# The even layer's sums of squares for the next norm: additions on GpSimd and one matmul behind the output projection

## The edit

The keys of the sums made inside L0, `("C0", 0)` and `("L0", 1)` to `("L0", 7)`, join the list PRE, so ScalarE's waits for a free slot of `sq` are on GpSimd's additions. GpSimd makes the seven additions of a tile behind its halo copy and ahead of its casts. TensorE's eight sum matmuls between `au` and `eo` are taken out, and one matmul is put behind `eo`, ahead of the convolution.

```diff
-PRE = [(ps, i) for ps in ("F0", "F1") for i in range(1, NT)] + [("L1", 0)] + [("FN", i) for i in range(NT)]
+PRE = [(ps, i) for ps in ("F0", "F1") for i in range(1, NT)] + [("L1", 0), ("C0", 0)] + [("L0", i) for i in range(1, NT)] + [("FN", i) for i in range(NT)]
...
             g.wait_ge(self.hsh_in.s, self.hsh_in[i])
             g.tensor_copy(self.hsh[:, :, 0:8, 1:4], self.hsh[:, :, 32:40, 0:3]).then_inc(G.up(("fill", i)))
+            self.pool_presum(g, ("L0", i + 1) if i + 1 < NT else ("C0", 0))
...
             self.group(pe, ("au", i, fc), "a", lambda dc: self.l0_wi[:, 3, dc, fc * 128:(fc + 1) * 128], lambda dc: xn[:, dc, :], 8)
-        self.pe_sums(pe, ("L0", i + 1) if i + 1 < NT else ("C0", 0), range(8))
         if i > 0:
             self.pe_even_out(pe, i - 1)
+        self.pe_presum(pe, ("L0", i + 1) if i + 1 < NT else ("C0", 0))
         pe.wait_ge(self.hsh_in.s, self.hsh_in[i])
         pe.wait_ge(G.s, G["fill", i])
```

## The program it belongs to

```python
def rmsnorm(x, g):
    xf = x.astype(jnp.float32)
    y = xf * lax.rsqrt(jnp.mean(xf * xf, axis=-1, keepdims=True) + EPS)
    return (y * g.astype(jnp.float32)).astype(x.dtype)
...
for i in range(DEPTH):                      # DEPTH = 2
    if i % 2 == 0:                          # the even layer
        hn = rmsnorm(x, e_norm[j])
        proj = hn @ e_w_in[j]               # 1024 -> 2048
        a_u, a_v, b_a, b_g = jnp.split(proj, ...)
        out_a = gmlp_spatial_gate(jax.nn.gelu(a_u), jax.nn.gelu(a_v), ...)
        out_b = conformer_conv(b_a, b_g, ...)   # gate, causal conv(31), layernorm, silu
        mix = jnp.concatenate([out_a, out_b], axis=-1) @ e_w_out[j]
    else:
        ...                                 # state-space layer
    x = x + mix
    x = x + cross_attention(rmsnorm(x, ca_norm[i]), ...)
    x = x + swiglu(rmsnorm(x, ffn_norm[i]), ...)
return rmsnorm(x, final_norm)
```

## The kernel as it stood

| | |
|---|---|
| time before, median of 3 (lowest to highest) | 3580.23 us (3571.88 to 3593.78) |
| span of the profiled execution, slowest core | 3570.9 us |
| TensorE matmul busy | 3228.9 us (90%) |
| VectorE busy | 1397.5 us (39%) |
| ScalarE busy | 1161.1 us (33%) |
| GpSimd busy | 441.6 us (12%) |
| share of TensorE in the chain that ended last | 75% |

### Its profile

One profiled execution on the slowest core, in us unless ns is written; L12 is line 12 of the kernel. 1 busy time (PEld: TensorE's weight loads), 2 busy tenths in 40 slices (PEclk: granted clock), 3 DMA queues, 4 the chain that ended last, 5 costly groups with the idle time before them and its releaser, 6 DMA issues.

```text
span 3570.9 us, 49478 instructions; the slowest of 8 cores (3527.4 to 3570.9 us)
## 1 busy us (share of the span) xinstructions
PE 3228.9 (90%) x17255; PEld 1595.6 (45%) x17255; DVE 1397.5 (39%) x2358; ACT 1161.1 (33%) x2281; POOL 441.6 (12%) x355
## 2 busy tenths in 40 slices
PE   2427999979999999999999889899999999999998
PEld 2213555544444444444444546554444444444443
DVE  2604454545642122221222667766632322223222
ACT  1234565545531211122112234365522232223221
POOL 2013011110000000000001123230001111101100
PEclk9758999989999999999999889899999999999999
DMA  7781333247753111011112545558570111011100
GB/s 143 147 215 33 93 87 101 81 124 180 193 138 81 36 48 48 18 36 42 48 48 87 153 127 166 183 175 215 154 183 1 48 48 48 1 48 48 48 10 39
DMA packets 149136, 331.94 MB, mean 93 GB/s; under 512 B 82464, under 2 KB 82720, under 8 KB 141600
## 3 DMA queue, kind: packets, MB, share of 16 engines
q1 hardware_dynamic: 141120, 252.72, 22.1%
q0 software_dynamic: 7776, 76.06, 11.4%
HBM read 256.91 MB, written 115.87 MB: 104 GB/s over the span
## 4 chain that ended last, share of the span: by engine, by line
PE 75%; DMA 9%; ACT 5%; SPq 3%; issue 3%; DVE 3%; POOL 1%; ACTq 0%; DVEq 0%; POOLq 0%
PE ps L588 68%; DMA scr_m<-stg 2%; PE ps L729 2%; ACT sq L964 1%; SPq L273 1%; POOL xC L511 1%; DMA mask<-c_mask 1%; ACT bsh L1105 1%; DMA xA<-scr_res 1%; SPq L267 1%; PE ps L561 1%; PE ps L912 1%; DMA scr_vw<-stg 1%; DVE xn L1275 1%; PE ps L783 1%
## 5 line engine op out<-in xcount | busy, mean ns | idle before, releaser
L588 PE MATMUL ps<-xn,wgu 128*128 128x512 bf16 x5632 | 1227.7, 380 | 10.4 <-ACT scr L1195 7.0
L588 PEld LDWEIGHTS ps<-xn,wgu 128*128 128x128 bf16 x5632 | 551.7, 98 | 680.1 <-issue 18.8
L1195 ACT ACTIVATE scr<-ps 128x512 f32<-128x512 f32 x352 | 210.0, 597 | 1339.7 <-PE ps L588 1339.0
L1583 DVE TENSOR_TENSOR hid<-scr,ps 128x512 bf16<-128x512 f32 x352 | 242.0, 688 | 954.5 <-PE ps L588 655.3
L588 PE MATMUL ps<-hid,wdn 128*128 128x512 bf16 x2816 | 612.5, 380 | 0.0
L588 PEld LDWEIGHTS ps<-hid,wdn 128*128 128x128 bf16 x2816 | 276.0, 98 | 332.5 <-issue 1.6
L588 PE MATMUL ps<-xn,l_wi 128*128 128x512 bf16 x1024 | 245.5, 397 | 21.3 <-DVE xn L1275 13.5
L588 PE MATMUL ps<-cpt,cvw 128*128 128x512 bf16 x1024 | 230.5, 385 | 5.7 <-ACT cpt L1169 5.7
L588 PE MATMUL ps<-cm,xn 128*128 128x512 bf16 x1024 | 223.9, 379 | 0.0
L1282 DVE TENSOR_TENSOR xA<-xA,ps 128x512 f32<-128x512 f32 x136 | 92.3, 686 | 322.1 <-PE ps L588 321.7
L580 POOL TENSOR_TENSOR rstd<-sq 128x512 f32<-128x512 bf16 x23 | 26.5, 1154 | 1466.6 <-ACT sq L964 1466.6
(11 more groups left out here) (264 smaller groups left out, 2995.9 us busy)
## 6 DMA issues: line engine op xcount, KB each, us to landing
xA<-scr_res SPq DMA_DIRECT2D x68, 512.0 KB, 6.4
xB<-scr_res SPq DMA_DIRECT2D x68, 512.0 KB, 6.6
scr_res<-xA SPq DMA_DIRECT2D x52, 512.0 KB, 4.3
scr_res<-xC SPq DMA_DIRECT2D x52, 512.0 KB, 4.9
scr_res<-xB SPq DMA_DIRECT2D x48, 512.0 KB, 3.3
xC<-scr_res SPq DMA_DIRECT2D x48, 512.0 KB, 6.9
wgu<-ffn_gu POOLq DMA_DIRECT2D x22, 1024.0 KB, 12.0
wdn<-ffn_dn POOLq DMA_DIRECT2D x8, 1408.0 KB, 29.5
```

The source lines that it names most:

```text
L588: i = pe.matmul(pb, lhs(k), rhs(k), start=k == 0, stop=k == n - 1)
L1195: a.activation(self.scr[:, hc % 2, :], self.bank_of(("ga", li, u, hc)), AF.Silu).then_inc(A.up(("ev", "ga", li, u, hc)))
L1583: v.tensor_tensor(self.hid[:, hc, :], self.scr[:, hc % 2, :], self.bank_of(("up", li, u, hc)), ALU.mult).then_inc(V.up(("hid", li, u, hc)))
```

## Timing with the edit

New time over old: 1.020, so slower.

The changed kernel took 3654.36 us (3640.94 to 4103.13, 4 runs) beside 3587.01 us (3571.88 to 3913.3, 4 runs) for the kernel before. The ratio is 1.020, 95% interval 1.0164 to 1.0237: slower by 1.6 to 2.4%. In the highest run of each, the cores of a die ran at a lower clock; the ratio leaves those two out.

A forecast was written before the change was run, and what follows sets the result against it. The prediction took TensorE to set the even layer's pace, delayed by additions behind GpSimd's halo copy. Losses of 7 x 7.2 + 12 = 62 us on 3580 us gave 3642 us, range 3615 to 3668 us.

The forecast's parts named there:

- The engines keep the program's order, so a waiting copy holds seven additions: Tile 3, even layer: GpSimd's additions, 1.155 us each, stand behind its halo copy, which ends only at 495.65 us.
- The squares need the first three additions, not the last: ScalarE, tile 3: squares 4 to 7 wait for the first additions; the last needs the third and ends at 499.9 us.
- The fifth projection group stops for the bank: TensorE's output projection, tile 3: after four groups it stands 10 us for the PSUM bank the first Gelu must empty.
- The way to the other side: Counter-case: if Gelus did not hold the banks, only 3.3 us per tile would be gone, 26 us in eight, giving 3554 us.
- 3.3 us per tile come from the sums taken out: TensorE before the output projection: removing seven of eight sum matmuls and their wait for ScalarE saves 3.3 us per tile.
- 7.2 us lost in each of tiles 1 to 6: Even layer: the convolution of tile 3 starts near 507.8 instead of 500.6 us, 7.2 us lost per such tile.
- A tile's loss carries over to the next: Between tiles of the even layer: the shift persists, since the next tile's transfer starts from the same point of its projection.
- About 7 us lost in tile 0: Tile 0, without output projection: the convolution waits for all seven additions, copy plus 8.3 us, about 7 us lost.
- Nearer 12 us lost in tile 7: Tile 7 of the even layer: a copy took 4.28 us there, so the loss is nearer 12 us.
- The sum of 62 us: Whole even layer: 7 x 7.2 + 12 = 62 us lost, added to 3580 us.
- the main chain: Even layer: late halo copy delays additions, squares, Gelus and PSUM banks, so projection and convolution start late, 7.2 us per tile.

## Afterwards

### Why the prediction was right

It said 3642 us (3615 to 3668) and slower with a chance of 0.90; the kernel took 3654 us, ratio 1.020.

The main cause: GpSimd's additions were put behind its halo copy, which waits for a transfer that lands 16 to 19 us after a tile's first squares (23 us in tile 7). ScalarE's squares 4 to 7 need the first three additions to free their slots, so they and the Gelus behind them were late, and TensorE waited 69.1 us in seven tiles for PSUM banks that those Gelus empty, plus 9.3 us in tile 0. With the additions moved ahead of the copy and nothing else changed, the kernel took 0.9983 of the time before (0.9959 to 1.0008): the loss is gone while every addition is still made.

- **The engines keep the program's order, so a waiting copy holds seven additions.** Right. In tile 3 ScalarE stood 16.12 us and was released by the first addition, which GpSimd began 0.5 us after the copy's start. The Trainium skill ("PSUM — Partial Sum Buffer", "Engine vs sequencer instructions") says that the queues of ScalarE, VectorE and GpSimd are strictly first in, first out. The trace agrees: the additions' data were there 16 us earlier.
- **The squares need the first three additions, not the last.** Right. With additions 1 to 3 ahead of the copy and 4 to 7 behind it the ratio was 1.0026 (0.9989 to 1.0062), and ScalarE's last square ended 5.8 us after its first began.
- **The fifth projection group stops for the bank.** Right. TensorE made four groups, stood 8.8 us in tile 3 (10 us were forecast, 8.8 to 10.0 us in tiles 1 to 6) and was released by a Gelu. With the Gelus made ahead of the squares, that wait was gone and the ratio was 1.0134 (1.0092 to 1.0175). The banks carry 2.8 us of a tile's 8.9 us. Without their wait a tile still lost 6.1 us, because the single matmul stands ahead of the convolution and needs the last addition.
- **The way to the other side: without the bank wait only the gain of 3.3 us per tile is left, 3554 us in all.** Wrong: with the bank wait removed and the additions left behind the copy, the kernel was still 1.3% slower than before, as TensorE then waited 64.2 us for the last addition.
- **3.3 us per tile come from the sums taken out.** Nearly. The projection started 6.3 us after the first squares instead of 9.3 us: 3.0 us. There it began as `au` ended; in five other tiles it waited another 0.4 to 1.4 us for the transfer of `bs`, and in tiles 1 to 6 it began 6.3 to 7.7 us after the first squares, 6.9 us on average, where 6.0 us were forecast.
- **7.2 us lost in each of tiles 1 to 6.** Mis-sized: 8.9 us on core 0, 7.9 to 9.3 us over the eight cores. The forecast has the convolution 30.3 us after the first squares; on core 4 it came after 32.4 us on average. The term left out is TensorE's clock behind the wait. From the end of the wait to the convolution 7.3 us were forecast and 9.4 us measured, at a granted clock of 0.71 to 0.80; in tile 3 the clock was 0.53 of full speed in the first 3.9 us after an 8.8 us standstill. The projection also began 0.9 us later than forecast, and the wait for the bank was shorter, 9.0 us on average where 10 us were forecast; these two nearly cancel. In those 3.9 us the matmuls of 512 columns followed each other every 0.43 us instead of 0.216 us. The Trainium skill ("TensorE: Matmul & The Clock Gate", "Wait — 56ns, not 53.3ns?") has 426.7 ns and 215.7 ns for that at the two clocks, and the trace agrees. The kernel before had such a place: on core 0 the convolution of tile 7, behind a wait of 8.5 us, took 10.6 us instead of 8.2 us, at a granted clock of 0.76.
- **A tile's loss carries over to the next.** Right. From the start of convolution 3 to the first squares of tile 4 it is 34.98 us in the kernel before and 34.97 us in the changed one, so nothing is made up in between.
- **About 7 us lost in tile 0.** Right: 7.3 us on core 0, counted from the first squares. One term in it was too small: from the copy's end to the convolution 9.5 us passed and not 8.3 us, since an addition starts every 1.3 us and not every 1.155 us.
- **Nearer 12 us lost in tile 7, as a copy took 4.28 us there.** The size came out on six of eight cores (12.3 to 14.7 us), the reason given did not. On those six the copy had taken 0.51 to 0.67 us before; on the two where it had taken 4.28 and 5.04 us, the loss was 6.0 and 6.1 us, as it takes 0.51 us on every core of the changed kernel. What makes tile 7 dearer is the late transfer, 23 us after the first squares: before, the convolution started 0.25 us after the copy's end, so it had none of the 5 us of work that lay between the two in tile 3. Now it starts 13.9 us after it.

The sum of 62 us came near because the main chain was right; on core 0, 66.1 us were measured. There the errors of tiles 1 to 6 (10 us too little) and of tile 7 (6 us too much) partly cancel, and that is luck. Over the eight cores the means of the three parts are 7.4 us in tile 0, 8.6 us in each of tiles 1 to 6 and 11.6 us in tile 7, about 70 us together.

### What to carry to other kernels

Work handed to an idle engine starts when the instructions ahead of it in that engine's program have had their waits, not when its data is there; look at what the last one ahead waits for, and when that lands. Then follow the buffers: slots and banks that the late work holds stop engines that have nothing to do with its result. What a tile loses depends on how much work lay behind that last wait before: 5 us of it in tile 3, none in tile 7, which lost the more for it. A forecast wait of TensorE should be priced with the lower clock behind it, read from a place in the trace where it stood as long.

### What was not expected of the hardware

- A wait's clock cost falls on whatever comes next. Behind the projection's wait of 8.8 us it was 1.8 us on four projection groups. With the wait just ahead of the convolution (5.8 to 6.8 us in tiles 1 to 6 of one core, with the Gelus made first), the convolution took 9.3 to 10.8 us instead of 8.2 us. Behind shorter waits of 2.1 to 3.8 us (tiles 1 to 6 of a core, with the copy between additions 3 and 4) it took 9.0 to 9.8 us in four tiles and 8.2 us in two, behind 2.1 and 3.4 us, so the length of the wait alone doesn't decide it.
- The halo copy on GpSimd can last until VectorE is through with a run of instructions. It takes 0.51 us as a rule. In the kernel before it took 4.28 and 5.04 us in tile 7 of two cores; with the additions ahead of the copy it took 1.1 to 4.9 us in tile 7 of seven cores. In all nine cases it began while VectorE made the eight blocks of `xn` from `xC` and `rstd` (5.4 us together), and it ended 0.36 to 0.38 us after the last of them. First the kernel before, core 0, then the kernel with the additions ahead of the copy, core 1:

```profile
734.68 5.38 DVE L1275 SCALAR_TENSOR_TENSOR xn<-xC,gv,rstd 128x512 bf16<-128x512 f32 x8
736.15 4.28 POOL L453 COPY hsh<-hsh 128x384 bf16<-128x384 bf16 x1 [19.36 <-DMA hsh<-hb]
...
721.31 5.38 DVE L1276 SCALAR_TENSOR_TENSOR xn<-xC,gv,rstd 128x512 bf16<-128x512 f32 x8
725.00 2.06 POOL L454 COPY hsh<-hsh 128x384 bf16<-128x384 bf16 x1 [10.84 <-DMA hsh<-hb]
```

On the eight cores of the five profiled kernels there are 320 of these copies. Ten meet such a run: nine last as said, the tenth, begun 0.33 us into the run, took 0.78 us. The other 310 take 0.51 to 0.71 us. In the changed kernel `rstd`, and with it `xn`, comes later, so no copy meets the run. No kernel moved only this, so the cause is read from the coincidence.
